# Recurrence features of a two-direction RWKV mixer, computed without GpSimd and with other tile layouts

### What is the reference?

```python
dec = w0[:, None, None, :] + jnp.einsum('zbtr,zrd->zbtd', jnp.tanh(...), w2)
logw = -jax.nn.softplus(-dec.astype(f32)) - 0.5
w = heads(jnp.exp(-jnp.exp(logw)))
a = heads(jax.nn.sigmoid(...))
kt = heads(k)[None] * (1 + (a - 1) * heads(k_a.astype(f32)))
S_f, y_f = _rwkv_scan(S0[0], (r, w[0], kk, kk * a[0], kt[0], v), False)
S_b, y_b = _rwkv_scan(S0[1], (r, w[1], kk, kk * a[1], kt[1], v), True)
bonus = jnp.sum(jnp.sum(r[None] * kt * r_k.astype(f32), axis=-1, keepdims=True), axis=0) * v
```

### What does the change do?

- The decay tile and the sums become six runs of 129: one zero in front of each chunk's 128 tokens. The scan then writes 774 elements, and its element t is the exclusive sum of token t, element t+1 the inclusive. T1 and T2 are two views of one tile; the subtraction is gone. The zeros are written once, by two memsets.
- GpSimd has nothing in the stage. VectorE takes its two products. The rate's map 0.5(x+1) isn't an instruction of ScalarE any more: `(x+1)*K`, and then `(0.5*that)*exponential`, are two scalar-tensor-tensor instructions on VectorE, the second in the key product's place.
- Each unit scales its own share of the bonus by r_k and r in one instruction, and TensorE sums both directions on PSUM: 4 matmuls in each unit.
- The diagonal blocks lie in HBM as [2048 rows][6 chunks][32] instead of [6 chunks][16 heads][4096]. A store writes one run of 768 bytes a partition instead of six of 128; `squares` gathers 2048 pieces of 128 bytes by a load instead of 64 rows of 4096.

```diff
-    reset = np.ones((1, 768), np.float32)
-    reset[0, ::128] = 0
+    reset = np.ones((1, 774), np.float32)
+    reset[0, ::129] = 0
...
-    Ad, Td = P.dram([2, 6, 16, 4096], "Ad"), P.dram([2, 6, 16, 4096], "Td")
+    Ad, Td = P.dram([2, 2048, 6, 32], "Ad"), P.dram([2, 6, 16, 4096], "Td")
...
-    lw = P.sb([128, 2, 768], name="lw", ctx=c)
+    lw = P.sb([128, 2, 6, 129], name="lw", ctx=c)
...
-    t1_ = P.sb([128, 2, 768], name="t1", ctx=c)
-    t2_ = P.sb([128, 2, 768], name="t2", ctx=c)
-    kts = P.sb([128, 512], name="kts", ctx=c)
+    t1_ = P.sb([128, 2, 6, 129], name="t1", ctx=c)
+    kts_ = P.sb([128, 2, 512], name="kts", ctx=c)
...
-    dg = P.sb([128, 2, 6, 2, 32], name="dg", ctx=c)
+    dg = P.sb([128, 2, 2, 6, 32], name="dg", ctx=c)
...
             e.wait_ge(*P.dve.at('features', n))
-            e.wait_ge(*P.pool.at('features', n))
...
-            if z:
-                e.wait_ge(*P.dve.at('kts', kf))
-                for g in range(4):
-                    ins = e.matmul(P.psum[:, bb, g * 16 + 2 * kf:g * 16 + 2 * kf + 2], kts[:, g * 128:(g + 1) * 128], heads[:], True, True)
-                ins.then_inc(*P.pe.inc('kts', kf))
+            e.wait_ge(*P.dve.at('kts', n))
+            for g in range(4):
+                ins = e.matmul(P.psum[:, bb, g * 16 + 2 * kf:g * 16 + 2 * kf + 2], kts_[:, z, g * 128:(g + 1) * 128], heads[:], (n, g) == (0, 0), z == 1)
+            ins.then_inc(*P.pe.inc('kts', n))
...
-                e.wait_ge(*P.dve.at('decay', n - 2))
-            for j, dst in ((0, lw[:, n % 2, :]), (1, ia[:, n % 3, :])):
+                e.wait_ge(*P.dve.at('centred', n - 2))
+            if n == 0:
+                e.wait_ge(*P.dve.at('pads'))
+            for j, dst in ((0, lw[:, n % 2, :, 1:129]), (1, runs(ia[:, n % 3, :]))):
...
-                    e.activation(dst[:, a:b], P.bank(*key)[:, 0:b - a], ACT.Tanh, scale=0.5, bias=col((6, 8)[j] + z, kf)).then_inc(*P.act.inc(*key))
+                    e.activation(dst[:, a // 128:b // 128, :], runs(P.bank(*key)[:, 0:b - a]), ACT.Tanh, scale=0.5, bias=col((6, 8)[j] + z, kf)).then_inc(*P.act.inc(*key))
...
                     e.wait_ge(*P.dve.at('kac'))
-                    e.activation(ka[:, n % 3, :], dst, ACT.Identity, scale=kac[:, 0, kf:kf + 1], bias=kac[:, 1, kf:kf + 1]).then_inc(*P.act.inc('ka', n))
-                    e.wait_ge(*P.act.last())
-                    e.activation(dst, dst, ACT.Copy, scale=0.5, bias=0.5).then_inc(*P.act.inc('ia', n))
+                    e.activation(ka[:, n % 3, :], ia[:, n % 3, :], ACT.Identity, scale=kac[:, 0, kf:kf + 1], bias=kac[:, 1, kf:kf + 1]).then_inc(*P.act.inc('ka', n))
...
-            T1, T2 = t1_[:, n % 2, :], t2_[:, n % 2, :]
+            T1, T2 = t1_[:, n % 2, :, 1:129], t1_[:, n % 2, :, 0:128]
             ra, e1, e2 = (((T1, 1.0), (T2, 1.0), (T1, -1.0)), ((T2, -1.0), (T1, -1.0), (T2, 1.0)))[z]
             e.wait_ge(*P.dve.at('centred', n))
-            e.activation(Lm[:, z, kf, :], L_[:, n % 2, :].rearrange("p (c t) -> p c t", t=128)[:, :, 127], ACT.Copy, scale=0.5).then_inc(*P.act.inc('Lm', n))
-            e.wait_ge(*P.dve.at('decay', n))
+            e.activation(Lm[:, z, kf, :], L_[:, n % 2, :].rearrange("p (c t) -> p c t", t=129)[:, :, 128], ACT.Copy, scale=0.5).then_inc(*P.act.inc('Lm', n))
...
-            e.activation(O[:, 1, 0:512], ra[0][:, 0:512], ACT.Exp, scale=ra[1]).then_inc(*P.act.inc('er', n))
-            e.activation(O[:, 2, :], e2[0], ACT.Exp, scale=e2[1]).then_inc(*P.act.inc('ek', n))
-            e.activation(O[:, 0, :], e1[0], ACT.Exp, scale=e1[1]).then_inc(*P.act.inc('b', n))
+            e.activation(runs(O[:, 1, 0:512]), ra[0][:, 0:4, :], ACT.Exp, scale=ra[1]).then_inc(*P.act.inc('er', n))
+            e.activation(runs(O[:, 2, :]), e2[0], ACT.Exp, scale=e2[1]).then_inc(*P.act.inc('ek', n))
+            e.activation(runs(O[:, 0, :]), e1[0], ACT.Exp, scale=e1[1]).then_inc(*P.act.inc('b', n))
...
+        for i in range(2):
+            e.memset(lw[:, i, :, 0], 0.0).then_inc(*P.dve.inc())
+        P.dve.name('pads')
...
-            W = lw[:, n % 2, :]
...
-            e.tensor_tensor_scan(L, reset[:], W, 0.0, MUL, ADD).then_inc(*P.dve.inc())
-            Lv = L.rearrange("p (c t) -> p c t", t=128)
-            T1, T2 = t1_[:, n % 2, :], t2_[:, n % 2, :]
+            e.tensor_tensor_scan(L, reset[:], lw[:, n % 2].rearrange("p c t -> p (c t)"), 0.0, MUL, ADD).then_inc(*P.dve.inc())
+            Lv = L.rearrange("p (c t) -> p c t", t=129)
             e.wait_ge(*P.dve.last())
             if n >= 2:
                 e.wait_ge(*P.act.at('b', n - 2))
-            e.scalar_tensor_tensor(out=T1.rearrange("p (c t) -> p c t", t=128), in0=Lv[:, :, 127:128].to_broadcast([128, 6, 128]), scalar=-0.5,
+            e.scalar_tensor_tensor(out=t1_[:, n % 2], in0=Lv[:, :, 128:129].to_broadcast([128, 6, 129]), scalar=-0.5,
                                    in1=Lv, op0=MUL, op1=ADD).then_inc(*P.dve.inc('centred', n))
-            e.wait_ge(*P.dve.last())
-            e.tensor_tensor(T2, T1, W, SUB).then_inc(*P.dve.inc('decay', n))
...
             O, AI = o[:, n % 3], ka[:, n % 3, :]
             r, k, K = rt_[:, kf % 3, :], kt_[:, kf % 3, :], kk[:, kf, :]
+            e.wait_ge(*P.act.at('lora2', n, 1, 1))
+            if n >= 3:
+                e.wait_ge(*s_f[n % 3].at('F', n - 3))
+                e.wait_ge(*P.pe.at('features', n - 3))
+            e.scalar_tensor_tensor(out=O[:, 3, :], in0=ia[:, n % 3, :], scalar=1.0, in1=K, op0=ADD, op1=MUL).then_inc(*P.dve.inc())
+            e.wait_ge(*P.dve.last())
             e.wait_ge(*P.act.at('ek', n))
-            e.wait_ge(*P.pool.at('kia', n))
-            e.tensor_tensor(O[:, 3, :], O[:, 3, :], O[:, 2, :], MUL).then_inc(*P.dve.inc('fk', n))
+            e.scalar_tensor_tensor(out=O[:, 3, :], in0=O[:, 3, :], scalar=0.5, in1=O[:, 2, :], op0=MUL, op1=MUL).then_inc(*P.dve.inc('fk', n))
             e.wait_ge(*s_rk[kf % 3].at('rk', kf))
+            e.wait_ge(*P.act.at('er', n))
+            e.tensor_tensor(O[:, 1, 0:512], O[:, 1, 0:512], r, MUL).then_inc(*P.dve.inc('fr', n))
             e.wait_ge(*P.act.at('ka', n))
             e.tensor_tensor(AI, AI, k, MUL).then_inc(*P.dve.inc())
             e.wait_ge(*P.dve.last())
             e.tensor_tensor(O[:, 2, :], O[:, 2, :], AI, MUL).then_inc(*P.dve.inc('fb', n))
-            if z == 0:
-                if kf:
-                    e.wait_ge(*P.pe.at('kts', kf - 1))
-                e.tensor_copy(kts[:], AI[:, 0:512]).then_inc(*P.dve.inc())
-            else:
-                e.tensor_tensor(kts[:], kts[:], AI[:, 0:512], ADD).then_inc(*P.dve.inc())
-                e.wait_ge(*P.dve.last())
-                e.scalar_tensor_tensor(out=kts[:], in0=kts[:], scalar=col(12, kf), in1=r, op0=MUL, op1=MUL).then_inc(*P.dve.inc('kts', kf))
+            if n >= 2:
+                e.wait_ge(*P.pe.at('kts', n - 2))
+            e.scalar_tensor_tensor(out=kts_[:, z, :], in0=AI[:, 0:512], scalar=col(12, kf), in1=r, op0=MUL, op1=MUL).then_inc(*P.dve.inc('kts', n))
             e.wait_ge(*P.act.at('b', n))
             e.tensor_tensor(O[:, 0, :], O[:, 0, :], K, MUL).then_inc(*P.dve.inc('features', n))
...
     def pool(e):
-        fence(P, e, 'rw_project', *stored)
-
-        def A(n, kf, z):
-            O = o[:, n % 3]
-            e.wait_ge(*P.act.at('ia', n))
-            e.wait_ge(*P.dve.at('kk', kf))
-            if n >= 3:
-                e.wait_ge(*s_f[n % 3].at('F', n - 3))
-                e.wait_ge(*P.pe.at('features', n - 3))
-            e.tensor_tensor(O[:, 3, :], kk[:, kf, :], ia[:, n % 3, :], MUL).then_inc(*P.pool.inc('kia', n))
-
-        def B(n, kf, z):
-            O = o[:, n % 3]
-            e.wait_ge(*P.act.at('er', n))
-            e.wait_ge(*s_rk[kf % 3].at('rk', kf))
-            e.tensor_tensor(O[:, 1, 0:512], O[:, 1, 0:512], rt_[:, kf % 3, :], MUL).then_inc(*P.pool.inc('features', n))
-
-        in_order(A, B, skip)
         P.end('rw_features', P.pool)
...
             O, f, s = o[:, n % 3], rows(kf), s_f[n % 3]
             e.wait_ge(*P.dve.at('fk', n))
             e.dma_start(F['k', z][f, :], O[:, 3, :]).then_inc(*s.inc())
-            e.wait_ge(*P.pool.at('features', n))
+            e.wait_ge(*P.dve.at('fr', n))
             e.dma_start(F['r', z][f, 0:512], O[:, 1, 0:512]).then_inc(*s.inc())
             e.wait_ge(*P.dve.at('fb', n))
             e.dma_start(F['b', z][f, :], O[:, 2, :]).then_inc(*s.inc())
...
-                e.dma_start(Ad[z][:, 2 * kf + hd, :].rearrange("c (p s) -> p c s", p=128), dg[:, n % 2, :, hd, :]).then_inc(*s_d[n % 2].inc())
+                e.dma_start(Ad[z][(2 * kf + hd) * 128:(2 * kf + hd) * 128 + 128], dg[:, n % 2, hd]).then_inc(*s_d[n % 2].inc())
...
         def squares(n):
             for z in range(2):
-                e.dma_start(A_of(n)[64 * z:64 * z + 64].rearrange("p a b -> p (a b)"),
-                            Ad[z][ORDER[z][n]].rearrange("h (d n) -> (h d) n", d=4)).then_inc(*s_sa[n % 2].inc())
```

(1 more changed line is left out.)

13 lines of the change are left out of this document (6 added, 7 removed).

### What does the profiler show before the change?

The page is one execution under the profiler, slowest core; times in us unless marked ns, Lnnn a source line. Parts: engine busy times, 40 slices in busy tenths (PEclk is TensorE's granted clock), DMA queues, the critical chain, the costliest instruction groups (busy, mean ns, idle before and its releaser), DMA issues.

```text
span 3979.5 us, 61941 instructions
## 1 busy us (share of the span) xinstructions
PE 3596.6 (90%) x26877; PEld 2467.8 (62%) x26877; DVE 1787.6 (45%) x2917; ACT 1332.0 (33%) x2397; POOL 658.1 (17%) x834
## 2 busy tenths in 40 slices
PE   6999989999998995569998699888989999989998
PEld 5777775344345864458887443224856888856887
DVE  3325650122126448842436512224865455865453
ACT  3225622111113557634443210002334234334233
POOL 1211020000001113355643100000101210011210
PEclk8999999999999997666998899999989999989999
DMA  6521257988984526843442699996213322212222
GB/s 246 189 84 59 83 209 283 369 316 317 374 313 155 168 85 216 245 147 114 118 139 67 232 356 419 420 420 279 88 43 106 101 85 95 88 43 98 96 93 74
DMA packets 311376, 739.32 MB, mean 186 GB/s; under 512 B 68104, under 2 KB 144400, under 8 KB 261952
## 3 DMA queue, kind: packets, MB, share of 16 engines
q1 hardware_dynamic: 299008, 697.41, 47.8%
q0 software_dynamic: 12096, 37.96, 3.0%
HBM read 673.41 MB, written 61.89 MB: 185 GB/s over the span
## 4 chain that ended last, share of the span: by engine, by line
PE 75%; DVE 9%; DMA 6%; ACT 6%; issue 2%; POOL 1%; SPq 0%; POOLq 0%; DVEq 0%; ACTq 0%
PE ps L62 71%; DMA raw<-in_moe_w_dram 5%; PE ps L66 4%; DVE o L75 1%; DVE mx L75 1%; ACT TZ L72 1%; DVE b L84 1%; ACT cr L72 0%; ACT b L72 0%; DVE t L81 0%; ACT c L72 0%; DVE b L75 0%; DMA c<-in_w_ple_gate_dram 0%; DMA c<-in_w_in_dram 0%; ACT Q L72 0%
## 5 line engine op out<-in xcount | busy, mean ns | idle before, releaser
L62 PE MATMUL ps<-raw,xinT 128*64 128x512 f32 (+1 forms) x4096 | 590.1, 491 | 32.7 <-DMA raw<-in_moe_w_dram 23.7
L62 PEld LDWEIGHTS ps<-raw,xinT 128*64 128x64 f32 (+1 forms) x4096 | 195.2, 123 | 400.6 <-issue 287.9
L62 PE MATMUL ps<-wp,hp 128*128 128x512 f32 x1024 | 313.8, 393 | 8.6 <-ACT wp L72 8.6
L62 PE MATMUL ps<-cr,oTr 128*128 128x512 f32 (+2 forms) x1024 | 255.6, 381 | 2.2 <-ACT oTr L72 1.8
L75 DVE TENSOR_TENSOR mx<-mx,ps 128x512 f32<-128x512 f32 x188 | 126.7, 685 | 248.4 <-PE ps L62 148.2
L62 PEld LDWEIGHTS ps<-wp,hp 128*128 128x128 f32 x1024 | 193.7, 190 | 48.9 <-issue 8.8
L62 PEld LDWEIGHTS ps<-cr,oTr 128*128 128x128 f32 x1024 | 187.5, 188 | 37.6 <-ACT oTr L72 2.2
L62 PE MATMUL ps<-wp,hTr 128*128 128x512 f32 x512 | 194.4, 389 | 0.0
L62 PE MATMUL ps<-raw,hidT 128*64 128x512 f32 x768 | 178.2, 603 | 3.5 <-DMA raw<-in_moe_w_dram 3.5
L62 PE MATMUL ps<-ar,naxh 128*128 128x512 f32 x576 | 147.8, 407 | 19.2 <-DVE ar L75 8.8
L75 DVE TENSOR_TENSOR wp<-c,wp 128x1536 fp32r<-128x1536 f32 x32 | 60.6, 1894 | 180.9 <-ACT wp L72 180.9
(11 more groups left out here) (556 smaller groups left out, 7079.1 us busy)
## 6 DMA issues: line engine op xcount, KB each, us to landing
raw<-in_moe_w_dram SPq DMA_DIRECT2D x384, 1024.0 KB, 7.7
c<-in_w_in_dram SPq DMA_DIRECT2D x28, 2048.0 KB, 8.8
mx<-in_ada_w_dram SPq DMA_DIRECT2D x14, 2048.0 KB, 8.0
...
```

What stands on the lines that cost most here:

```text
L62: return self.e.matmul(out, lhsT, rhs, start=start, stop=stop, skip_group_check=True) if self.e is not None else self
```

### How fast was the old version?

| | |
|---|---|
| median of 3 runs | 3979.19 us (3974.68 to 3990.74) |
| span of the profiled execution | 3979.5 us |
| TensorE, VectorE, ScalarE, GpSimd busy in it | 90%, 45%, 33%, 17% |
| the features stage, first scan to last product | 1501.92 to 1672.31 us |
| first row of the solve behind it | 1690.45 us |

### Did it help?

Change in run time: -0.76%.

| | before | after |
|---|---|---|
| median (lowest to highest), us | 3979.2 (3974.7 to 3990.7), 4 runs | 3951.8 (3943.9 to 3955.4), 4 runs |
| profiled span, us | 3979.5 | 3946.3 |
| stage: first scan to the end of the last product | 170.4 | 141.6 |
| mean unit, scan 2 to scan 15 | 10.56 | 8.83 |
| way: last product to the first row of the solve | 18.1 | 14.4 |

The ratio after/before is 0.9924, 95% interval 0.9902 to 0.9946, so 21.5 to 39 us are gained. The forecast of 27.6 us less was met, by a sum in which one term, the way to the solve, was 4.4 us off. The profiled executions differ in two more places, 5.7 us more ahead of the stage and 6.4 less behind the way.

What follows compares the result with a forecast made beforehand. VectorE, busy 135.32 of 137.33 us, was taken to bound the recurrence-feature stage. Stage 28.6 us less, memsets 0.3 more, stores 1.3 less, first load 2.0 more: 3979.2 - 27.6 = 3951.6 us, range 3942 to 3970.

Steps and rivals of the forecast that it cites:

- VectorE undisturbed, 8.56 us a unit: Recurrence-feature stage: VectorE's instructions in one new unit, summed from start to start without stretching, take 8.56 us.
- The stretching, 2.44 us a unit: Recurrence-feature stage: VectorE's two-input instructions stand still for GpSimd's, 2.44 of 10.56 us a unit, gone with GpSimd's last instruction.
- Rival 2: Recurrence-feature stage: stretching comes of DMA or ScalarE traffic and stays; 11.0 us a unit, time 3984.6 us; chance 0.06.
- One unit in five at 9.9: Recurrence-feature stage: TensorE, partly at its lower clock, keeps one unit in five at 9.9 us; mean 8.8 us.
- The 0.63 of queue and 0.5 of issue: Turned features' store on SyncE: 0.63 us less queue and some 0.5 us less issue shorten the chain to ScalarE's map.
- DMA work 8.6 to 7.9 us a unit: Recurrence-feature stage: diagonal blocks stored in longer pieces cut a unit's DMA work from 8.6 to 7.9 us.
- The stage, 141.8: First scan to the end of the last product: 141.8 us after the change, 28.6 less than 170.4.
- The way to the solve: Last product to the triangular solve's first row, 18.1 us before: lighter stores save 1.3, a longer first load costs 2.0.
- Tail -1.3 and first load +2.0: At the stage's end two units' diagonal stores are 1.3 us lighter; the solve's first load of 128-byte pieces is 2.0 longer.
- The loop in every unit (9.4 to 9.9): Recurrence-feature stage: turned store's landing or slower TensorE decides every unit; time 3960.6 us at 9.4, 3968 at 9.9; chance 0.20.
- Dear gathers: Solve's loads: 128-byte pieces gathered at 150 ns each make the first load 38 us, the time about 3987; chance 0.05.
- No gain since DMA ends the stage: Recurrence-feature stage: already ends by its DMA, so the change does nothing there; chance 0.09 together with the rest.

Runs made afterwards that it cites:

- Stores first: Changed kernel with SyncE issuing the diagonal and turned stores of a unit ahead of the next unit's feature stores: 3944.0 us, ratio 0.9908.

### Why was the prediction right, and where not?

**VectorE undisturbed, 8.56 us a unit: right.** 8.54 measured, scan 1.76 (1.75 x 774/768), centring 0.97, the new product 0.95 + 0.04 (0.99 from start to start), the receptance product 0.69, the bonus 0.74. The upper bound for the new product, 1.13, can go. Adding up starts, and not durations, made this term hold.

**The stretching, 2.44 us a unit, is GpSimd's and goes: right, and shown** by the kernels with useless GpSimd work. Rival 2 is out on the cause. Its price of a unit, 11.0 us, is what GpSimd's reads make of the new kernel, 10.97; that its time, 3984.6, comes so near to 3983.3 is luck, since the stage is 3.9 us longer than its 174.8 and the way 4.0 shorter than before. GpSimd's two products take longer there than on VectorE (2.02 and 2.71 us in the earlier trace rows, 0.95 and 0.69 here).

**One unit in five at 9.9: the mean right by luck, the form wrong.** My step was that the landing "fits" and TensorE alone makes one unit in five long. In fact 8 of the 13 steps from 2 to 14 are over 8.54, by 3.8 us in all, so 0.29 a step where I had 0.26. I had written that I am wrong if the scan keeps waiting in most units, and by that sign this step is wrong. Two of the eight are TensorE's, 9.88 and the last, 8.92, together 1.7 us. Six others, 2.1 us that my sum did not have, wait 0.09 to 0.71 us for the landing of the turned store:

```profile
1599.93 0.99 SPq L120 DMA_DIRECT2D Ad<-dg  x2
1600.96 0.66 SPq L120 DMA_DIRECT2D Tb<-ot  x1
...
1605.89 0.87 ACT L72 ACTIVATE ot<-ps 128x384 f32<-128x384 f32 x2 [1.48 <-DMA Tb<-ot]
1606.65 1.06 ACT L72 ACTIVATE lw<-ps,pv 128x512 f32<-128x512 f32 x2
1607.73 0.84 ACT L72 ACTIVATE lw<-lw 128x768 f32<-128x768 f32 x1
```

The store is issued 1.51 us after the scan's start (0.1 to 1.5 over the stage, foretold 1.1), ScalarE waits for it until 1605.89, and the map ends at 1608.57, 9.1 us in. From landing to the map's end it is 2.7 us, so a landing later than 5.8 us after the scan's start makes the next scan wait. I had this landing 5.66 us after the scan's start less 0.5 and 0.63, so 4.5; in the six steps that wait for it it is 5.9 to 6.4. Two things failed. The 0.63 of queue and 0.5 of issue did not come: the two diagonal stores cost SyncE 0.94 to 1.01 us instead of 1.14, and the store then takes 4.2 to 4.9 us at a DMA share of 0.88, where it took 3.5 to 4.9. And the 5.66, like the 5.3 of the other unit that I read, was early for the kernel before: where ScalarE waited for this landing, in 12 of its steps, it came 5.3 to 6.6 us after the scan's start, with a median of 6.3. Less the 0.2 of issue that did come, that is 6.1, and the waits could have been foretold.

In the last long step, 14, the landing costs ScalarE 0.21 us, and the map would still have been in time but for TensorE, for which it waits 0.35 and 0.17 us behind it:

```profile
1631.30 0.87 ACT L72 ACTIVATE ot<-ps 128x384 f32<-128x384 f32 x2 [0.21 <-DMA Tb<-ot]
1632.52 0.69 ACT L72 ACTIVATE lw<-ps,pv 128x512 f32<-128x512 f32 x1 [0.35 <-PE ps L62]
1633.38 0.47 ACT L72 ACTIVATE lw<-ps,pv 128x256 f32<-128x256 f32 x1 [0.17 <-PE ps L62]
```

Stores first ended these seven and left 9.88, so all seven depend on the order of the stores; by what way it also ends the one for TensorE was not followed.

**Two memsets, 0.3 us: right**, 0.4.

**DMA work 8.6 to 7.9 us a unit: right** within 0.2; by the shares of the windows it is 0.88 x 8.83 = 7.8. (A piece of 768 bytes between the two prices is 36 ns, not 37; the term stays 0.6.)

**The stage, 141.8: right**, 141.6. Its 28.8 us are 12.3 of the products, 10.3 of the view and 0.2 of the layout when each is alone, and 4.6 of the bonus and 2.8 of the layout in the company of the rest; these don't add up to a sum, since the layout only counts once VectorE has gaps, and stretching moves to the next instruction.

**The way to the solve: wrong.** Tail -1.3 and first load +2.0 gave 0.7 us more; it is 3.7 less. The two terms themselves hold: between the kernels that differ by the layout alone the load is issued 2.6 and 1.3 us earlier and takes 1.8 and 1.6 longer, together -0.8 and +0.3. What I left out is how late SyncE is when the stage ends. Before and after, its last unit's first feature store and the solve's first load:

```profile
1669.70 2.22 SPq L120 DMA_DIRECT2D Tk<-ot  x1
...
1673.02 0.35 SPq L120 DMA_DIRECT2D Fk<-o  x1
...
1685.19 1.55 SPq L120 DMA_DIRECT2D mx<-Ad  x2
```

```profile
1645.29 0.64 SPq L120 DMA_DIRECT2D Tk<-ot  x1
...
1647.19 0.35 SPq L120 DMA_DIRECT2D Fk<-o  x1
...
1657.32 2.04 SPq L120 DMA_DIRECT2D mx<-Ad  x2
```

Before, the store goes out 0.7 us after VectorE's last product (1672.31), after the change 2.1 us before its end (1649.24), and the load follows at +8.1 us where it came at +12.9. It isn't the pace of the units: the changed kernel with GpSimd's reads has the longest unit of all and the same way, 14.1. Of the 2.8 us by which the store is earlier, 0.9 come from VectorE, which now takes 5.86 us instead of 4.99 from the last product of unit 14 to that of unit 15, so that SyncE has more time. The other 1.9 are SyncE's queue: from the issue of unit 14's last feature store to that of this one it is 3.8 us instead of 5.7, most of it the `Tk` store, whose issue took 2.22 us before and 0.64 after. The remaining 2.0 us to the load are also issues in that queue; the layout alone accounts for them on the kernel before (10.1 us from this store to the load instead of 12.2). The stores first bring the way down to 12.5. What makes single issues as long as 2.2 us stays open.

That this load is the path holds before too, though the earlier trace rows put the wait of the solve's first row down to `TZ`: this memset of GpSimd ended at 1690.45, in the same moment as the load landed (5.2 us after 1685.19), and the code of the row waits for the load and for an earlier memset (1672.38), not for `TZ`.

So stage and way together gained 32.5 us in the traces, where I had 27.9; the medians of the runs say 27.5, with the interval reaching from 21.5 to 39. That the forecast met the median to 0.2 us is in part luck: an error of 4.4 us is well inside what a few executions leave open.

**The other rivals.** The loop in every unit (9.4 to 9.9): no, but it is nearer than I gave it: 8 of 13 steps, by 0.09 to 1.34 us. Dear gathers: no, 1.6 to 1.8 us for the first one. No gain since DMA ends the stage: no.
